# A fused decoder layer on eight cores: who rounds the weights of the second FFN, and in what order the first transfers go out

## The chip, the cores and the metric

One Trainium2 chip, all 8 cores. Each core runs the same program on its own data; no core waits for another. The time is device microseconds of the slowest core. The kernel before takes 853.83 us, the median of 3 runs (853.14 to 854.0).

## The reference

One decoder layer on 512 tokens of width 1024, in float32:

```
x = x + 0.5 * swiglu(rms_norm(x, ffn1_norm), ffn1_w_gate, ffn1_w_up, ffn1_w_down)
x = x + hybrid_mixer(rms_norm(x, mix_norm), w_in, ...)
x = x + 0.5 * swiglu(rms_norm(x, ffn2_norm), ffn2_w_gate, ffn2_w_up, ffn2_w_down)
return rms_norm(x, final_norm)
```

`swiglu` is `(silu(x @ w_gate) * (x @ w_up)) @ w_down` with a hidden width of 2816; the mixer joins a state space branch and a sparse attention branch. The change touches the start of the first FFN and the second FFN.

## The kernel before

**Tiling.** Each core owns 64 of the 512 tokens. It computes the first FFN and what the mixers need of earlier tokens for a window of 512 tokens (`T`), and everything after the mixers for its own 64 (`OWN`). Activations are kept transposed, features on the partitions, in `KD` = 8 blocks of 128.

**Halves.** Every matrix product is made of float32r operands that are split in two: a high half, the value rounded to float32r, and a low half, the rest. A window product is three matmuls for each block, high x high, low x high and high x low (`window`, lines 1379 to 1381). For the 64 own tokens the two halves of the activations stand beside each other as 128 columns, and one matmul with `wH` and one with `wL` do (`own`, lines 1402 and 1403).

**Panels.** The weights come as 240 panels of 128 x 1024 floats (512 KB), in the order in which the list `STEPS` uses them. SyncE issues all their transfers from one queue (`load`, line 557); a panel that takes over a raw buffer waits until the low half of the buffer's last panel has been made. Then for every panel ScalarE makes the high half `wH` (`split_hi`, line 701), VectorE the low half `wL` by a subtraction (`split_lo`, line 975), and TensorE uses both. The two split functions are called up to a step's own panel plus five (`split_ahead`), and ScalarE waits until TensorE has done with the panel that held the split buffer six panels before (`wait_slot`). The exception is `hi_on_dve` (line 248): of the panels of the second FFN (174 to 239), those whose number divides by six have both halves made by VectorE, the high one by `tensor_copy` (line 973). There are eleven of them: 174, 180, ... 234. Two semaphores, `hi_act` and `hi_dve`, with the counts in `HI_COUNT`, tell a reader which high half is there.

**Order.** Each engine runs one program in order, written by a loop over `STEPS`: there is no scheduler. If an instruction waits, everything behind it on that engine waits too.

**The opening.** SyncE issues x as four transfers of two blocks each, with panels between them (lines 559 to 562): x blocks 0 and 1, panel 0, blocks 2 and 3, blocks 4 and 5, panel 1, blocks 6 and 7, panel 2, and so on. ScalarE scales and rounds the blocks to `aH` (line 782) and splits panel 0 behind block 0, panel 1 behind block 3 and panel 2 behind block 5; VectorE follows with `aL` (line 1107) and `wL` in the same order. Then ScalarE squares the eight blocks (line 786) and VectorE adds them up in `sqacc` (line 1114). TensorE multiplies panels 0 and 1 with x (`up1`, steps 0 and 1), and then sums `sqacc` over the partitions with a matmul by `ones` (`sum` 0, line 1419), which needs all eight squares. Two more windows of the first FFN follow at once; the norm is applied to the products.

**The second FFN.** `STEPS` goes by units `u` of 256 hidden features: four `up2` panels, whose product ScalarE moves to `tm` (line 755), `uturn`, a transposition by TensorE (line 1489), and two `down2` panels: six panels for each unit. Of a unit's hidden tile ScalarE makes the SiLU (line 949), VectorE the product `hid2` (line 1333), ScalarE its high half in `hS` (line 769) and VectorE the low one (line 1068). The program of VectorE runs through one unit in this order: three panels' halves, low half of the hidden tile, three panels' halves, `hid2`. ScalarE's has `hS`, three or four high halves, SiLU, two high halves, `tm`.

```python
                if k in (0, 3, 5):
                    split_hi(k // 2 + 1)
...
                    if hi_on_dve(p):
                        wait_slot(dve, p)
                        V.tensor_copy(wH[SPLIT_OF[p]][:, 0:WIDTH[p]], raw[SLOT_OF[p]][:, 0:WIDTH[p]]).then_inc(hi_dve, 1)
```

Of the kernel before, what the change touches and what calls it, by code (L numbers as in the profile page):

```python
# [23 lines left out]
ACT = mybir.ActivationFunctionType  # L24
AX = mybir.AxisListType

P = 128
# [27 lines left out]
FAR = 1.0e30  # L55
SLOT = KD * P
SPLIT_A, SPLIT_B = 4, 2

RAW_SLOTS = [(4, None, None), (1, ("logit", PAIRS - 1), "queries"), (5, ("pv", 1), "attention"), (1, ("own", "gs1", 3), "own"),
             (1, ("att", KD // 2 - 1, 1), "values"), (8, ("x", XB - 1), "window"), (1, ("y", G - 1), "decays"),  # L60
# [104 lines left out]
PANEL, AUX, N_PANELS, N_AUX = {}, {}, 0, 0  # L165
# [6 lines left out]
TOK0, FFN2 = PANEL[("tok", CH - 1)], PANEL[("up2", 0, 0)]  # L172
# [38 lines left out]
SPLIT_OF, SPLIT_BEFORE, _slots, _last = [], [], deque(range(SPLIT_A)), {}  # L211
# [16 lines left out]
SLOT_OF, BEFORE, FREED, _slots, _last, _new = [], [], [], deque(), {}, 0  # L228
# [16 lines left out]
LAP = [SLOT_OF[:n].count(SLOT_OF[n]) for n in range(N_PANELS)]  # L245


def hi_on_dve(p):

    return p >= FFN2 and p % 6 == 0  # L250


HI_COUNT = []
for _n in range(N_PANELS):
    HI_COUNT.append(1 + sum(hi_on_dve(q) == hi_on_dve(_n) for q in range(_n)))

WIDTH = [SLOT] * N_PANELS
for _s in STEPS:
    if _s[0] == "down1":
# [50 lines left out]
def build_layer(nc, x, w, const, outT):  # L310
    ctx = ExitStack()
    with ctx:
# [10 lines left out]
        raw = [sb(f"raw{i}", [SLOT]) for i in range(RAW_SLOTS[0][0])]  # L323
        wH = [sb(f"wH{i}", [SLOT], F32R) for i in range(SPLIT_A)]
# [3 lines left out]
        ident, upper, ones, fold2 = sb("ident", [P]), sb("upper", [P]), sb("ones", [P]), sb("fold2", [2, OWN])  # L328
# [109 lines left out]
        bank = [ent(nc.psum_tensor(f"bank{i}", [P, 512], F32)) for i in range(8)]  # L438

        def sem(name):  # L440
            return ent(nc.semaphore(name))

        raw_ready = [sem(f"raw_ready{i}") for i in range(len(FREED))]
        hi_act, hi_dve, lo_done, panel_done, aux_done, tok_done = [sem(n) for n in (
            "hi_act", "hi_dve", "lo_done", "panel_done", "aux_done", "tok_done")]
        x_loaded = [sem(f"x_loaded{i}") for i in range(4)]
        gains_loaded, const_loaded, const_made = sem("gains_loaded"), sem("const_loaded"), sem("const_made")
        ahi_done, alo_done, sq_done, sqacc_done, x_done = [sem(n) for n in (
# [43 lines left out]
        def wait_lo(eng, p):  # L492
            eng.wait_ge(lo_done, p + 1)

        def wait_hi(eng, p):
            eng.wait_ge(hi_dve if hi_on_dve(p) else hi_act, HI_COUNT[p])

        def wait_slot(eng, p):

            eng.wait_ge(raw_ready[SLOT_OF[p]], (LAP[p] + 1) * 16)  # L500
            if SPLIT_BEFORE[p] is not None:
                eng.wait_ge(panel_done, SPLIT_BEFORE[p] + 1)
            elif p >= MIX_FREE:

                eng.wait_ge(panel_done, MIX_FREE)
# [39 lines left out]
        @block.sync  # L545
        def _(sp):
            def load(p):
                if BEFORE[p] is not None:

                    wait_lo(sp, BEFORE[p])  # L550
                elif FREED[SLOT_OF[p]] == MIX[-1] and (SLOT_OF[p] - FIRST_WINDOW) // 2 < KD // 2 - 1:

                    sp.wait_ge(window_used, (SLOT_OF[p] - FIRST_WINDOW) // 2 + 1)
                elif FREED[SLOT_OF[p]]:

                    wait_product(sp, FREED[SLOT_OF[p]])
                sp.dma_start(raw[SLOT_OF[p]][:, 0:WIDTH[p]], w[p, :, 0:WIDTH[p]]).then_inc(raw_ready[SLOT_OF[p]], 16)

            for k in range(4):
                sp.dma_start(xT[:, 2 * k:2 * k + 2], x[:, 2 * k:2 * k + 2]).then_inc(x_loaded[k], 16)  # L560
                if k in (0, 2):
                    load(k // 2)
            for p in range(2, N_PANELS):
                load(p)
            for c in range(2):
                sp.wait_ge(out_ready, c + 1)
                sp.dma_start(outT[:, 4 * c:4 * c + 4], x3[:, 4 * c:4 * c + 4]).then_inc(out_sent, 16)
            sp.wait_ge(out_sent, 32)
# [121 lines left out]
        def _(act):  # L690
            A = nc.scalar.activation
            state = {"split": 0}

            def split_hi(upto):

                while state["split"] < upto:
                    p = state["split"]
                    state["split"] += 1
                    if not hi_on_dve(p):
                        wait_slot(act, p)  # L700
                        A(wH[SPLIT_OF[p]][:, 0:WIDTH[p]], raw[SLOT_OF[p]][:, 0:WIDTH[p]], ACT.Copy).then_inc(hi_act, 1)  # L701

            def silu_before(i):

# [74 lines left out]
            for k in range(KD):  # L779
                if k % 2 == 0:  # L780
                    act.wait_ge(x_loaded[k // 2], 16)
                A(aH[:, k], xT[:, k], ACT.Copy, scale=gains[:, 0, k:k + 1]).then_inc(ahi_done, 1)
                if k in (0, 3, 5):
                    split_hi(k // 2 + 1)
            for k in range(KD):
                A(xsq[:, k], xT[:, k], ACT.Square).then_inc(sq_done, 1)
            done = 0
            for step in STEPS:
# [22 lines left out]
                elif kind == "down1" and step[1] % 3 == 2:  # L811
                    n = step[1] // 3
# [46 lines left out]
                elif kind in ("B", "x"):  # L859
                    n = CONVS.index(step)  # L860
# [99 lines left out]
        def _(dve):  # L960
            V = nc.vector
# [4 lines left out]
            def split_lo(upto):  # L966

                while state["split"] < upto:
                    p = state["split"]
                    state["split"] += 1  # L970
                    if hi_on_dve(p):
                        wait_slot(dve, p)
                        V.tensor_copy(wH[SPLIT_OF[p]][:, 0:WIDTH[p]], raw[SLOT_OF[p]][:, 0:WIDTH[p]]).then_inc(hi_dve, 1)  # L973
                    wait_hi(dve, p)
                    V.tensor_tensor(wL[SPLIT_OF[p]][:, 0:WIDTH[p]], raw[SLOT_OF[p]][:, 0:WIDTH[p]],  # L975
                                    wH[SPLIT_OF[p]][:, 0:WIDTH[p]].bitcast(F32), ALU.subtract).then_inc(lo_done, 1)
# [128 lines left out]
            for k in range(KD):  # L1105
                dve.wait_ge(ahi_done, k + 1)
                STT(aL[:, k], xT[:, k], gains[:, 0, k:k + 1], aH[:, k].bitcast(F32), ALU.mult, ALU.subtract)\
                    .then_inc(alo_done, 1)
                if k in (0, 3, 5):
                    split_lo(k // 2 + 1)  # L1110
            for k in range(1, KD):
                dve.wait_ge(sq_done, k + 1)
                dve.wait_ge(sqacc_done, k)
# [3 lines left out]
            for step in STEPS:  # L1117
# [18 lines left out]
                elif kind == "down1" and step[1] % 3 == 2:  # L1136
                    n = step[1] // 3
# [74 lines left out]
                elif kind in ("B", "x"):  # L1212
                    n = CONVS.index(step)
# [14 lines left out]
                elif kind == "xtr":  # L1228

                    k = step[1]  # L1230
# [42 lines left out]
                elif kind == "logit":  # L1273
                    b = step[1]
                    n = b % 2
# [80 lines left out]
        def _(pe):  # L1356
            mm = nc.tensor.matmul
# [48 lines left out]
            def flat(ap):  # L1406
                return ap.rearrange("p a q -> p (a q)")

            for step in STEPS:
                kind = step[0]  # L1410
                k = step[1] if len(step) > 1 else 0
# [14 lines left out]
                elif kind == "down1":  # L1426
                    n, e = k // 3, k % 3
# [54 lines left out]
                elif kind in ("turn", "aturn", "sturn", "oturn", "uturn", "dturn"):  # L1482

                    n = TURNS.index(step)
# [3 lines left out]
                    for j in range(4):  # L1488
                        ins = mm(out[:, j * w_:(j + 1) * w_], tm[n % TM_RING][:, j * P:(j + 1) * P], fold,  # L1489
                                 start=True, stop=True)  # L1490
# [6 lines left out]
                elif kind == "cs":  # L1497

                    pe.wait_ge(a_ready, 1)
                    n = CH * HEADS  # L1500
# [8 lines left out]
                elif kind == "xtr":  # L1509
                    n = CONVS.index(("x", k))  # L1510
# [41 lines left out]
                elif kind == "ptr":  # L1552

                    pe.wait_ge(Dn_done, k + 1)
                    for c in range(CH):
                        ins = mm(out[:, c * P:(c + 1) * P], lg[k % 2][:, c * P:(c + 1) * P], Dn[k % 2][:],  # L1556
                                 start=True, stop=True)
                    ins.then_inc(aux_done, 1)
                elif kind == "pv":
                    pe.wait_ge(pT_done, 4 * k + 4)  # L1560
                    for b in range(4):
                        for c in range(CH):
                            ins = mm(out[:, b * P:(b + 1) * P], tokT[:, c, k * P:(k + 1) * P], pT[b][:, c],  # L1563
                                     start=c == 0, stop=c == CH - 1)
# [99 lines left out]
```

## Time and profile before

| | us |
|---|---|
| median of 3 runs | 853.83 |
| lowest, highest | 853.14, 854.0 |
| the profiled execution's own time | 852.96 |
| its span, core 6, the slowest | 851.2 |
| spans of all cores | 846.0 to 851.2 |
| busy on core 6: TensorE, VectorE, ScalarE, GpSimd | 785.3, 517.0, 409.3, 112.0 |

The profile is of one execution. A span runs from a core's first instruction to its last; the execution's own time has some 1.8 us around it. Times in the rows count from the start of the core's span. PE is TensorE, PEld its weight loads, DVE is VectorE, ACT is ScalarE, POOL is GpSimd and SP is SyncE, with a q for their queues' instructions. A row of a timeline has the start, the duration, the engine, the line of the kernel, the operation, the tiles it writes and reads, how many such instructions were merged (x3), and in brackets the idle time of the engine before it and who ended it. Durations of neighbours overlap a little, so the pitch from start to start is what a stream of them costs. A row of a stretch has its bounds and length, then for PE, PEld, DVE, ACT and POOL the busy us with the number of instructions, then the clock granted to TensorE as a share of full speed, the mean busy share of the DMA engines, and GB/s.

### The profile page before, as it was taken

How to read it: one execution, taken by the hardware profiler on the slowest of the kernel's cores; microseconds unless marked ns; L12 is line 12 of the kernel's file. 1: busy time of each engine (PE TensorE's matmuls, PEld its weight loads, DVE VectorE, ACT ScalarE, POOL GpSimd, SP SyncE). 2: the span in 40 equal slices, each digit the busy share in tenths (PEclk: the TensorE clock that was granted, in tenths of full speed). 3: DMA queues.
4: the chain of work that ended last, by engine and by line, in shares of the span. 5: the costliest groups of instructions: out<-in, count | busy, mean ns of one | idle time of the engine just before them, and what ended most of it. 6: DMA issues, size and time to landing. Idle time of an engine off the chain costs nothing.

```text
span 851.2 us, 9580 instructions; the slowest of 8 cores (846.0 to 851.2 us)
## 1 busy us (share of the span) xinstructions
PE 785.3 (92%) x3560; PEld 626.3 (74%) x3560; DVE 517.0 (61%) x664; ACT 409.3 (48%) x539; POOL 112.0 (13%) x134
## 2 busy tenths in 40 slices
PE   2999999999999999999998988979889989879995
PEld 1788888888888888888876766857778767667664
DVE  2743333333333333344868999878657677889994
ACT  3632222222222222224426655677568666677773
POOL 3122222212222000001400110210020030000000
PEclk9899999999999999999999999989999998989998
DMA  7332233222222223323534355444324879999950
GB/s 222 105 123 80 95 99 99 99 99 85 89 93 82 98 94 96 104 67 119 171 103 147 128 163 158 150 144 148 125 99 152 271 232 336 334 322 339 328 182 13
DMA packets 35806, 127.54 MB, mean 150 GB/s; under 512 B 4192, under 2 KB 4512, under 8 KB 35760
## 3 DMA queue, kind: packets, MB, share of 16 engines
q1 hardware_dynamic: 35424, 126.80, 45.3%
q8 instruction: 29, 0.48, 0.2%
q0 software_dynamic: 192, 0.11, 0.2%
q14 instruction: 17, 0.14, 0.1%
q10 hardware_dynamic: 144, 0.02, 0.0%
HBM read 126.64 MB, written 0.26 MB: 149 GB/s over the span
## 4 chain that ended last, share of the span: by engine, by line
PE 61%; DVE 27%; ACT 5%; issue 4%; DMA 2%; SPq 0%; POOL 0%; ACTq 0%; DVEq 0%
PE bank L1379 17%; PE bank L1380 17%; PE bank L1381 17%; DVE wL L975 15%; ACT wH L701 3%; DVE yc L1010 2%; PE bank L1402 2%; PE bank L1403 2%; DMA raw<-w 2%; DVE score L996 1%; DVE top L995 1%; PE bank L1489 1%; PE bank L1563 1%; PE bank L1556 1%; DVE wH L973 1%
## 5 line engine op out<-in xcount | busy, mean ns | idle before, releaser
L975 DVE TENSOR_TENSOR wL<-raw,wH 128x1024 fp32r<-128x1024 f32 (+2 forms) x240 | 293.1, 1242 | 212.4 <-ACT wH L701 211.1
L701 ACT ACTIVATE wH<-raw 128x1024 fp32r<-128x1024 f32 (+2 forms) x229 | 230.8, 1037 | 76.4 <-PE bank L1381 62.1
L1379 PE MATMUL bank<-aH,wH 128*128 128x512 f32 (+1 forms) x568 | 230.5, 406 | 21.9 <-DVE wL L975 16.1
L1380 PE MATMUL bank<-aL,wH 128*128 128x512 f32 (+1 forms) x568 | 225.3, 397 | 0.0
L1381 PE MATMUL bank<-aH,wL 128*128 128x512 f32 (+1 forms) x568 | 225.3, 397 | 0.0
L1379 PEld LDWEIGHTS bank<-aH,wH 128*128 128x128 f32 x568 | 110.0, 194 | 51.6 <-DVE wL L975 10.5
L1380 PEld LDWEIGHTS bank<-aL,wH 128*128 128x128 f32 x568 | 109.9, 193 | 26.2 <-issue 2.2
L1381 PEld LDWEIGHTS bank<-aH,wL 128*128 128x128 f32 x568 | 109.7, 193 | 25.2
L1402 PE MATMUL bank<-wH,aS 128*128 128x512 f32 x176 | 74.2, 422 | 4.4 <-issue 2.8
L1403 PE MATMUL bank<-wL,aS 128*128 128x512 f32 x176 | 71.6, 407 | 0.0
L1380 PE MATMUL bank<-hL,wH 128*128 128x512 f32 x176 | 69.8, 396 | 0.0
L1379 PE MATMUL bank<-hH,wH 128*128 128x512 f32 x176 | 69.8, 396 | 0.0
L1381 PE MATMUL bank<-hH,wL 128*128 128x512 f32 x176 | 69.8, 396 | 0.0
L765 ACT ACTIVATE hH<-hid 128x512 fp32r<-128x512 f32 x22 | 13.9, 632 | 113.2 <-POOL hid L617 113.2
L617 POOL TENSOR_TENSOR hid<-gate_a,up_s 128x512 f32<-128x512 f32 x22 | 28.4, 1291 | 188.3 <-DVE up_s L981 160.3
L1402 PEld LDWEIGHTS bank<-wH,aS 128*128 128x128 f32 x176 | 34.5, 196 | 17.1 <-issue 10.2
L1489 PEld LDWEIGHTS bank<-fold,tm 128*128 128x128 f32 x240 | 32.2, 199 | 12.2 <-issue 10.1
L761 ACT ACTIVATE gate_a<-gate_s 128x512 f32<-128x512 f32 x22 | 13.9, 632 | 56.3 <-DVE gate_s L981 56.3
L1403 PEld LDWEIGHTS bank<-wL,aS 128*128 128x128 f32 x176 | 34.6, 197 | 6.8
L981 DVE TENSOR_TENSOR up_s<-bank,rstd 128x512 f32<-128x512 f32 x22 | 15.2, 691 | 40.2 <-PE bank L1381 40.2
L1489 PE MATMUL bank<-fold,tm 128*128 128x64 f32 (+1 forms) x240 | 31.7, 278 | 8.3 <-ACT tm L755 8.2
L1380 PEld LDWEIGHTS bank<-hL,wH 128*128 128x128 f32 x176 | 33.1, 188 | 8.1
(256 smaller groups left out, 877.3 us busy)
## 6 DMA issues: line engine op xcount, KB each, us to landing
raw<-w SPq DMA_DIRECT2D x221, 512.0 KB, 4.4
raw<-w SPq DMA_DIRECT2D x16, 448.0 KB, 3.1
xT<-xT_in SPq DMA_DIRECT2D x4, 512.0 KB, 12.6
raw<-w SPq DMA_DIRECT2D x2, 444.0 KB, 3.0
raw<-w SPq DMA_DIRECT2D x1, 296.0 KB, 2.5
outT<-xsk SPq DMA_DIRECT2D x2, 128.0 KB, 1.8
convc<-convc POOLq DMA_DIRECT2D x1, 60.0 KB, 8.3
gains<-gains ACTq DMA_DIRECT2D x1, 16.0 KB, 6.2
```

The costliest lines, as they stand in the source:

```text
L617: gp.tensor_tensor(hid[:], gate_a[:], up_s[:], ALU.mult).then_inc(hid_done, 1)
L701: A(wH[SPLIT_OF[p]][:, 0:WIDTH[p]], raw[SLOT_OF[p]][:, 0:WIDTH[p]], ACT.Copy).then_inc(hi_act, 1)
L761: A(gate_a[:], gate_s[:], ACT.Silu).then_inc(silu_done, 1)
L975: V.tensor_tensor(wL[SPLIT_OF[p]][:, 0:WIDTH[p]], raw[SLOT_OF[p]][:, 0:WIDTH[p]], wH[SPLIT_OF[p]][:, 0:WIDTH[p]].bitcast(F32), ALU.subtrac ...
L981: return V.tensor_tensor(dst, out_of(step)[:, 0:cols.stop - cols.start], rstd[:, cols], ALU.mult)
L1010: chain.link(STT(y, xp[n % 2][:, k:k + T], convc[:, blk, k:k + 1], y, ALU.mult, ALU.add))
L1379: mm(out, h, rh(b), start=first and b == 0, stop=False)
L1380: mm(out, h, rl_(b), start=False, stop=False)
L1381: ins = mm(out, l, rh(b), start=False, stop=last and b == blocks - 1)
L1402: mm(out, halves[:, 2 * k + b], wH[SPLIT_OF[p]][:, cols], start=k == 0 and b == 0, stop=False)
L1403: ins = mm(out, halves[:, 2 * k + b], wL[SPLIT_OF[p]][:, cols], start=False, stop=k == k_last and b == 1)
L1489: ins = mm(out[:, j * w_:(j + 1) * w_], tm[n % TM_RING][:, j * P:(j + 1) * P], fold, start=True, stop=True)
```

## The change

ScalarE makes the high half of every panel, with one semaphore `hi_done`; the eleven copies on VectorE are gone. SyncE issues all four transfers of x ahead of panel 1, with only panel 0 between them, and ScalarE and VectorE split panels 1 and 2 behind the eight blocks of x rather than between them. TensorE issues 28 matmuls of 128 x 128 by 128 columns of `ones` into a bank that nothing else uses yet, before the first step.

```diff
+WARM = 28
...
-def hi_on_dve(p):
-
-    return p >= FFN2 and p % 6 == 0
-
-
-HI_COUNT = []
-for _n in range(N_PANELS):
-    HI_COUNT.append(1 + sum(hi_on_dve(q) == hi_on_dve(_n) for q in range(_n)))
...
         def wait_hi(eng, p):
-            eng.wait_ge(hi_dve if hi_on_dve(p) else hi_act, HI_COUNT[p])
+            eng.wait_ge(hi_done, p + 1)
...
             for k in range(4):
                 sp.dma_start(xT[:, 2 * k:2 * k + 2], x[:, 2 * k:2 * k + 2]).then_inc(x_loaded[k], 16)
-                if k in (0, 2):
-                    load(k // 2)
-            for p in range(2, N_PANELS):
+                if k == 0:
+                    load(0)
+            for p in range(1, N_PANELS):
                 load(p)
...
-                    if not hi_on_dve(p):
-                        wait_slot(act, p)
-                        A(wH[SPLIT_OF[p]][:, 0:WIDTH[p]], raw[SLOT_OF[p]][:, 0:WIDTH[p]], ACT.Copy).then_inc(hi_act, 1)
+                    wait_slot(act, p)
+                    A(wH[SPLIT_OF[p]][:, 0:WIDTH[p]], raw[SLOT_OF[p]][:, 0:WIDTH[p]], ACT.Copy).then_inc(hi_done, 1)
...
                 A(aH[:, k], xT[:, k], ACT.Copy, scale=gains[:, 0, k:k + 1]).then_inc(ahi_done, 1)
-                if k in (0, 3, 5):
-                    split_hi(k // 2 + 1)
+                if k == 0:
+                    split_hi(1)
+            split_hi(3)
...
-                    if hi_on_dve(p):
-                        wait_slot(dve, p)
-                        V.tensor_copy(wH[SPLIT_OF[p]][:, 0:WIDTH[p]], raw[SLOT_OF[p]][:, 0:WIDTH[p]]).then_inc(hi_dve, 1)
...
-                if k in (0, 3, 5):
-                    split_lo(k // 2 + 1)
+                if k == 0:
+                    split_lo(1)
+            split_lo(3)
...
+            pe.wait_ge(const_made, 1)
+            for _ in range(WARM):
+                mm(bank[7][:, 0:P], ones[:], ones[:], start=True, stop=True)
+
             for step in STEPS:
```

## Rows read from the trace of the kernel before

**Rows 1.** The spans of two cores and their mean granted clock

```profile
core 3: 846.0 us, clock 0.966
...
core 6: 851.2 us, clock 0.964
```

**Rows 2.** The column sum on TensorE, core 6, then core 3

```profile
32.00 1.02 PE L1419 MATMUL bank<-sqacc,ones 128*128 128x512 f32 x2
...
27.21 1.02 PE L1419 MATMUL bank<-sqacc,ones 128*128 128x512 f32 x2
```

**Rows 3.** Timeline of ScalarE in the opening, core 6: start, us, engine, line, operation

```profile
18.68 1.06 ACT L701 ACTIVATE wH<-raw 128x1024 fp32r<-128x1024 f32 x1 [5.72 <-DMA raw<-w]
19.64 1.32 ACT L782 ACTIVATE aH<-xT,gains 128x512 fp32r<-128x512 f32 x2
21.22 1.06 ACT L701 ACTIVATE wH<-raw 128x1024 fp32r<-128x1024 f32 x1 [0.26 <-DMA raw<-w]
```

**Rows 4.** Third and fourth transfer of x, core 6, with us to landing

```profile
2.17 0.61 SPq L560 DMA_DIRECT2D xT<-xT_in  x1
...
xT<-xT_in SPq DMA_DIRECT2D x1, 512.0 KB, 15.3
...
3.96 0.86 SPq L560 DMA_DIRECT2D xT<-xT_in  x1
...
xT<-xT_in SPq DMA_DIRECT2D x1, 512.0 KB, 16.0
```

**Rows 5.** Timeline of TensorE and VectorE in the opening, core 6

```profile
10.48 0.80 PE L1379 MATMUL bank<-aH,wH 128*128 128x512 f32 x1 [10.48 <-DVE wL L975]
...
21.71 0.80 PE L1379 MATMUL bank<-aH,wH 128*128 128x512 f32 x1 [5.86 <-DVE aL L1107]
...
25.57 4.67 DVE L1114 TENSOR_TENSOR sqacc<-xsq,sqacc 128x512 f32<-128x512 f32 x6
```

**Rows 6.** Busy time in the loop of the second FFN, core 6

```profile
771.00:829.00 58.00, 54.96 (x246) 39.69 (x246) 57.45 (x67) 44.79 (x61) 0.00 (x0) 0.98 0.84 284
```

**Rows 7.** Timeline of VectorE in the loop of the second FFN, core 6

```profile
788.45 0.28 DVE L1068 TENSOR_TENSOR hS<-rms,hS 128x128 fp32r<-128x128 f32 x1
788.65 0.68 DVE L973 CAST wH<-raw 128x1024 fp32r<-128x1024 f32 x1
789.37 3.50 DVE L975 TENSOR_TENSOR wL<-raw,wH 128x1024 fp32r<-128x1024 f32 x3
792.79 0.28 DVE L1333 TENSOR_TENSOR sqacc<-bank,Dn 128x128 f32<-128x128 f32 x1
...
796.39 0.28 DVE L1068 TENSOR_TENSOR hS<-sqacc,hS 128x128 fp32r<-128x128 f32 x1
```

**Rows 8.** Timeline of ScalarE in the same loop, core 6

```profile
793.10 0.31 ACT L769 ACTIVATE hS<-sqacc 128x128 fp32r<-128x128 f32 x1 [1.89 <-DVE sqacc L1333]
793.32 2.94 ACT L701 ACTIVATE wH<-raw 128x1024 fp32r<-128x1024 f32 x3
796.39 0.28 ACT L949 ACTIVATE Dn<-bank 128x128 f32<-128x128 f32 x1
```

**Rows 9.** Timeline of VectorE as that loop begins, core 6

```profile
768.76 2.36 DVE L975 TENSOR_TENSOR wL<-raw,wH 128x1024 fp32r<-128x1024 f32 x2 [0.35 <-ACT wH L701]
```

**Rows 10.** A late stretch, then the last two high halves, core 6

```profile
820.00:830.00 10.00, 9.44 (x42) 6.47 (x41) 9.93 (x13) 7.20 (x11) 0.00 (x0) 1.00 0.05 18
...
833.01 1.99 ACT L701 ACTIVATE wH<-raw 128x1024 fp32r<-128x1024 f32 x2
```

**Rows 11.** Core 2, third panel on ScalarE, column sum on TensorE

```profile
20.08 1.06 ACT L701 ACTIVATE wH<-raw 128x1024 fp32r<-128x1024 f32 x1 [1.28 <-DMA raw<-w]
...
32.07 1.02 PE L1419 MATMUL bank<-sqacc,ones 128*128 128x512 f32 x2
```

**Rows 12.** Timeline of TensorE, f32 matmuls of 128 columns, core 6

```profile
611.17 3.84 PE L1563 MATMUL bank<-pT,tokT 128*128 128x128 f32 x32 [1.75 <-DVE yv L1267]
```

**Rows 13.** Busy time of each engine in a stretch of the opening, core 6

```profile
22.00:24.00 2.00, 2.00 (x5) 1.53 (x5) 2.00 (x3) 2.00 (x5) 0.00 (x0) 0.50 0.76 262
```

More of the change, by code:

```diff
@@ L443, in build_layer @@
         raw_ready = [sem(f"raw_ready{i}") for i in range(len(FREED))]
-        hi_act, hi_dve, lo_done, panel_done, aux_done, tok_done = [sem(n) for n in (
-            "hi_act", "hi_dve", "lo_done", "panel_done", "aux_done", "tok_done")]
+        hi_done, lo_done, panel_done, aux_done, tok_done = [sem(n) for n in (
+            "hi_done", "lo_done", "panel_done", "aux_done", "tok_done")]
         x_loaded = [sem(f"x_loaded{i}") for i in range(4)]
```

## The prediction, made before the changed kernel was run

> **What bounds the kernel now.** I began with the spans of the cores. The slowest is core 6 at 851.2 us, and core 3 needs 846.0 [rows 1]. The cores run the same program, so the first question is where 5 us of difference come from. The norm's column sum (`sum` 0, line 1419), behind the first two weight panels on TensorE, starts at 32.00 on core 6 and at 27.21 on core 3 [rows 2]. What follows it takes 851.2 - 32.0 = 819.2 us on one and 846.0 - 27.2 = 818.8 on the other: nearly all of the spread is made in the opening, by how late the transfers land. So whatever moves that start on the slowest core moves the whole time by as much.
>
> The timeline of core 6 shows what the opening waits for. ScalarE takes its work in program order. It waits 5.72 us for the second weight panel (18.68), and only then rounds blocks 4 and 5 of x (19.64); then comes the third panel (21.22) [rows 3]. But blocks 4 and 5 had landed at 2.17 + 15.3 = 17.5, and the last pair of x at 3.96 + 16.0 = 20.0 [rows 4]. TensorE, which wants all eight blocks for its first product, sits idle 5.86 us until 21.71, then runs without a pause up to the sum at 32.00. VectorE's six accumulations of squares begin at 25.57 and end at 30.24, so they aren't last today [rows 5]. The order of ScalarE's queue, and behind it the order of the transfers, sets this stage.
>
> Then the second FFN by stage: from 771 to 829 us VectorE is busy 57.45 of 58 us, ScalarE 44.79, and TensorE's clock was granted at 0.98 on the mean [rows 6]. The timeline of VectorE shows the pattern: low half of the hidden tile at 788.45, a CAST of 0.68 at 788.65, three `wL`, the hidden product at 792.79, three more `wL`, and the next low half at 796.39 [rows 7]. That is a period of 796.39 - 788.45 = 7.94 us for six panels, with no idle time at all. ScalarE in the same period has 1.89 us of idle time ahead of `hS`, waiting for VectorE [rows 8]. VectorE sets the pace here.
>
> **The change, part by part.** (1) *Eleven CASTs leave VectorE* (panels 174, 180, ... 234, those from `FFN2` on that divide by six). From the start of the CAST to that of the next `wL` is 789.37 - 788.65 = 0.72 us [rows 7]. Eleven would be 7.9. One of them, for panel 186, isn't on the path: behind it, at 768.76, VectorE idled 0.35 us for a high half of ScalarE [rows 9], so it would only have waited longer. I take ten: **7.2 us**. The others follow in closed ranks (eight in the loop of eight periods, and two ahead of it, where VectorE's queue holds the residual sum and the `rstd2` reciprocal behind them).
>
> (2) *Eleven high halves go to ScalarE.* Three in a row take 2.94 us of which the last is 1.04, so 0.95 each. ScalarE's period of 7.94 minus 1.89 idle is 6.05; with one more it is 7.0. VectorE's becomes 7.94 - 0.72 = 7.22. ScalarE keeps 0.2 us of slack: cost **nothing**, covered by the idle time ahead of `hS`. It also has to be early enough. After `hid2` VectorE has two `wL` to do (2.3 us) before it wants the next panel, while ScalarE makes that one first (0.22 + 0.95). What queues behind the added activation are `tm` and the SiLU; the SiLU starts 796.39 - 792.79 = 3.6 us after `hid2` begins, at most 0.95 later from now on, and VectorE asks for its result at 7.2. If that cover failed, each period would grow by what ScalarE exceeds 7.22.
>
> The waits for a raw slot move with the copy, from VectorE to ScalarE; they cost something only if weights run short. The transfers end early in the stretch 820 to 830 (18 GB/s there), while the last two high halves start at 833.01 [rows 10]. The reserve of about 10 us shrinks by the FFN's 7.2 (the opening moves both alike), to about 3: still covered, but this is what is late next.
>
> (3) *x3 ahead of the second panel.* The bytes are the same and the queue (SP's) too, with one issue moved past one. I give x3 the second panel's landing, just ahead of 18.68, the second panel that of x3, 20.0 [rows 4], and the third its own, just ahead of 21.22, since ScalarE waited for both [rows 3]. ScalarE: blocks 4 and 5 from 17.5 (1.32 for two), blocks 6 and 7 from 18.8 to 20.1, the second high half to 21.1, the third from 21.2 to 22.2, squares from there. VectorE: the third low half ends 1.3 later, 23.5; from then seven accumulations (six took 4.67, so 5.5) end at 29.0. TensorE: block 4 can start a rounding (0.7) and a low half of about the same length after 17.5, at 19.0; from there, the same 32.00 - 21.71 = 10.3 us of matmuls end at 29.3. So there are two paths, 29.0 and 29.3: the accumulation is now level with TensorE. The sum starts at 29.3 and **2.7 us** go. On core 2 the sum starts at 32.07 and the third panel came at 20.08 [rows 11]; by the same steps that gives 20.1 + 1.0 + 1.3 + 5.5 = 27.9, a gain of 4.2: that is the upper end. The lower end is 0, if the shared loads are as late for x as they were for the panel behind it.
>
> (4) *28 matmuls of 128 columns of f32 at the start.* They go out as pairs: 16 such calls of line 1563 are 32 instructions in 3.84 us, 0.12 each [rows 12]. 56 take 6.7 us at that clock and 13.4 at half of it, from the moment that `ones` is filled, the first thing GpSimd does. They end some 8 to 15 us in. The first product could start at 10.48 today [rows 5]. At worst blocks 0 to 3 start 4 or 5 late, and x's next blocks come only at 19.0: cost **0**. Do they give something? In the stretch 22 to 24 the clock was granted at 0.50 [rows 13], the 1.2 GHz level, after TensorE had idled. Warm-up work in the first 10 us does nothing against an idle stretch from about 15 to 19, and without the half clock the sum would still wait for 29.0. Worth 0 to 0.3; I take 0.
>
> **Sum.** 852.96 (the profiled execution's own time) - 2.7 - 7.2 = 843.1. The median of the runs is 853.83, 0.87 above it, so the forecast is **843.9 us**.
>
> A rule against part 2: VectorE copies in 0.72 what ScalarE copies in 0.95 [rows 7, 8]. The Trainium skill (Perfetto Trace Analysis, Optimizing Scalar/DVE Operations) says that of operations either engine can do, VectorE does the one with a performance mode faster, but that with VectorE saturated moving work to ScalarE may pay. By its first half alone the change would cost 11 x (0.95 - 0.72) = 2.5 us; by its second half it pays, and the trace has the saturated case.
>
> **Rivals.** (A) The opening gives nothing, as transfers of eight cores at once land otherwise, or TensorE's half clock lasts longer. For: landings on core 6 are the latest of irregular ones. Against: 17.5 and 18.6 both lie before what ScalarE does today. Time 853.8 - 7.2 = 846.6.
> (B) ScalarE becomes the bound in the second FFN, at half of the gain, a period of 7.6: its slack was 0.2. Time 843.9 + 3.6 = 847.5. Against: its rows add up to 7.0.
> (C) Weights run short at the end: for it the reserve of 3 us and transfers that are never idle; 2 us lost, 845.9.
> (D) All eleven count and the opening gives 4.2: 853.8 - 12.1 = 841.7.
> (E) Slower: the 1.89 us ahead of `hS` are latency, not slack. ScalarE waits there for `hid2`, which waits for its own SiLU; if that loop sets the period, each of eight grows by 0.95, +7.6, less 2.7 and 1.4 for the two CASTs before: 857.3. It decides once a period exceeds 7.94. Against it: VectorE has no idle time in the loop [rows 7].
> (F) Nothing measurable moves, as other stages give it all back: 853.8.
>
> **How the numbers follow.** Chances: forecast 0.58, A 0.12, B 0.12, C 0.06, D 0.05, E 0.04, F 0.03. The range 841.0 to 848.0 holds all but E and F and what lies beyond D and B. This measurement can tell about 0.2% (1.7 us) from no change. Faster 0.93, same 0.03, slower 0.04.
>
> **What would show it.** Right: `sum` 0 on the slowest core at about 29.3, VectorE's period at 7.2 with no idle time, ScalarE's idle ahead of `hS` down to about 0.2, and the last landing before its high half. Wrong: idle of VectorE on `wH` in the loop (B), on a transfer (C), or the sum still at 31 or later (A). If the warm-up runs past 15 us and the first product is late, part 4 failed.

## The result, and the profile after

The changed kernel takes **842.75 us**, the median of 4 runs (841.67 to 844.37), against 853.74 (853.14 to 854.0) of the kernel before: a ratio of 0.9873, with a 95% interval of 0.9846 to 0.9899. The forecast was 843.9. The profiled execution is the one of 844.37 us, the slowest of the four. In some executions of the experiments further down single cores ran at a lower granted clock, which lengthens their stretches and the median by some us. The first view is that of the cores:

```profile
core 6: 842.6 us, clock 0.966
```

Core 6 is again the slowest, 8.6 us below [rows 1]; the median runs differ by 11.0. To see where the time went I cut each core's span at three instructions: the column sum `sum` 0 on TensorE, the last reciprocal of `grms` on VectorE, ahead of which no panel of the second FFN is split, and the last low half of the hidden tile. On core 6 these are, before (the first cut is [rows 2]):

```profile
725.35 0.55 DVE L1039 RECIPROCAL grms<-grms 128x64 f32<-128x64 f32 x1
...
837.22 0.29 DVE L1068 TENSOR_TENSOR hS<-sqacc,hS 128x128 fp32r<-128x128 f32 x1 [0.38 <-ACT hS L769]
```

and after:

```profile
29.20 1.10 PE L1413 MATMUL bank<-sqacc,ones 128*128 128x512 f32 x2 [0.84 <-DVE sqacc L1104]
...
724.23 0.55 DVE L1028 RECIPROCAL grms<-grms 128x64 f32<-128x64 f32 x1
...
828.62 0.29 DVE L1057 TENSOR_TENSOR hS<-sqacc,hS 128x128 fp32r<-128x128 f32 x1 [0.38 <-ACT hS L760]
```

The same cuts on all eight cores, as means, in us:

| | start to sum 0 | middle | second FFN | tail | sum |
|---|---|---|---|---|---|
| before | 30.4 | 693.5 | 111.3 | 14.0 | 849.1 |
| after | 27.3 | 693.6 | 104.5 | 13.9 | 839.2 |
| difference | -3.1 | +0.1 | -6.8 | -0.1 | -9.9 |

Each row is one execution. Both halves of the change show in their own stretch, and nothing of it in the middle. The middle spreads from 691.6 to 695.0 among the cores of one execution, though, which is more than the opening gives. On core 6 the sum came 2.8 us earlier and the middle took 695.0 for 693.4 before, so this core reached the second FFN only 1.1 us earlier. The size of a term of 1 us can therefore be read from its stretch, and hardly from the span.

**The opening**, timeline of TensorE on core 6. The one wait of 5.86 in [rows 5] has become three shorter ones, 3.29, 1.85 and 0.42, and the last ends at 22.47:

```profile
1.05 8.41 PE L1401 MATMUL bank<-ones 128*128 128x128 f32 x56 [1.05 <-POOL epsc L568]
10.52 0.50 PE L1369 MATMUL bank<-aH,wH 128*128 128x512 f32 x1 [1.06 <-DVE wL L964]
...
16.88 0.50 PE L1369 MATMUL bank<-aH,wH 128*128 128x512 f32 x1 [3.29 <-DVE aL L1096]
...
20.39 0.50 PE L1369 MATMUL bank<-aH,wH 128*128 128x512 f32 x1 [1.85 <-DVE aL L1096]
...
22.47 0.50 PE L1369 MATMUL bank<-aH,wH 128*128 128x512 f32 x1 [0.42 <-DVE wL L964]
```

The 56 small matmuls end at 9.5, an early end of the 8 to 15 that I gave them. ScalarE and VectorE in the same stretch, for [rows 3]:

```profile
15.32 1.34 ACT L773 ACTIVATE aH<-xT,gains 128x512 fp32r<-128x512 f32 x2 [4.27 <-DMA xT<-xT_in]
18.83 1.33 ACT L773 ACTIVATE aH<-xT,gains 128x512 fp32r<-128x512 f32 x2 [2.17 <-DMA xT<-xT_in]
20.09 1.06 ACT L692 ACTIVATE wH<-raw 128x1024 fp32r<-128x1024 f32 x1
21.35 1.06 ACT L692 ACTIVATE wH<-raw 128x1024 fp32r<-128x1024 f32 x1 [0.20 <-DMA raw<-w]
22.32 4.26 ACT L778 ACTIVATE xsq<-xT 128x512 f32<-128x512 f32 x8
```

```profile
23.59 0.69 DVE L1104 TENSOR_TENSOR sqacc<-xsq 128x512 f32<-128x512 f32 x1
24.38 4.67 DVE L1104 TENSOR_TENSOR sqacc<-xsq,sqacc 128x512 f32<-128x512 f32 x6
```

ScalarE now waits for x alone, and the last high half starts where I put it (21.35, forecast 21.2). VectorE's seven accumulations end at 29.05 (forecast 29.0), and the bracket of the sum's row above says that it waited 0.84 us for them. TensorE was done before, at 28.4: on this core its matmuls keep the full clock, where [rows 13] had 0.50, the 1.2 GHz level (on cores 0, 3 and 5 a stretch at 0.50 comes after the change too). The windows (bounds, length, busy time with instructions for five engines, granted clock, DMA share, GB/s):

```profile
14.00:16.00 2.00, 0.00 (x0) 0.00 (x0) 0.00 (x0) 0.68 (x2) 0.00 (x0) 1.00 0.87 291
...
22.00:24.00 2.00, 1.57 (x8) 1.26 (x8) 1.97 (x3) 2.00 (x5) 0.00 (x0) 1.00 0.38 96
```

**The second FFN**, VectorE and then ScalarE on core 6, for [rows 7] and [rows 8]:

```profile
791.41 0.28 DVE L1057 TENSOR_TENSOR hS<-sqacc,hS 128x128 fp32r<-128x128 f32 x1
791.61 3.49 DVE L964 TENSOR_TENSOR wL<-raw,wH 128x1024 fp32r<-128x1024 f32 x3
795.02 0.28 DVE L1323 TENSOR_TENSOR rms<-bank,Dn 128x128 f32<-128x128 f32 x1
...
798.63 0.28 DVE L1057 TENSOR_TENSOR hS<-rms,hS 128x128 fp32r<-128x128 f32 x1
```

```profile
802.55 0.31 ACT L760 ACTIVATE hS<-sqacc 128x128 fp32r<-128x128 f32 x1 [0.47 <-DVE sqacc L1323]
802.77 3.89 ACT L692 ACTIVATE wH<-raw 128x1024 fp32r<-128x1024 f32 x4
```

The period is 798.63 - 791.41 = 7.22, still without idle time on VectorE, and ScalarE keeps 0.47 of idle time ahead of `hS`. Of the reserve of weights, for [rows 10]:

```profile
818.00:824.00 6.00, 5.81 (x34) 4.79 (x33) 6.00 (x8) 4.88 (x7) 0.00 (x0) 1.00 0.02 8
```

```profile
824.41 1.99 ACT L692 ACTIVATE wH<-raw 128x1024 fp32r<-128x1024 f32 x2
```

8 GB/s over 6 us are 48 KB, the end of one panel. In windows of 0.5 us the last bytes of it move from 819.0 to 819.5, and its high half starts at 824.41 + 0.95 = 825.4. Over 5 us are left.

**Where the loop begins** there is something that I had not read. On core 0, VectorE's timeline before:

```profile
763.28 0.28 DVE L1333 TENSOR_TENSOR sqacc<-bank,Dn 128x128 f32<-128x128 f32 x1
763.48 0.68 DVE L973 CAST wH<-raw 128x1024 fp32r<-128x1024 f32 x1
764.20 2.36 DVE L975 TENSOR_TENSOR wL<-raw,wH 128x1024 fp32r<-128x1024 f32 x2
...
771.42 0.28 DVE L1068 TENSOR_TENSOR hS<-rms,hS 128x128 fp32r<-128x128 f32 x1
```

after, VectorE, and ScalarE beside it:

```profile
758.03 0.28 DVE L1323 TENSOR_TENSOR sqacc<-bank,Dn 128x128 f32<-128x128 f32 x1
758.96 1.23 DVE L964 TENSOR_TENSOR wL<-raw,wH 128x1024 fp32r<-128x1024 f32 x1 [0.64 <-ACT wH L692]
760.68 1.23 DVE L964 TENSOR_TENSOR wL<-raw,wH 128x1024 fp32r<-128x1024 f32 x1 [0.49 <-ACT wH L692]
...
766.76 0.29 DVE L1057 TENSOR_TENSOR hS<-rms,hS 128x128 fp32r<-128x128 f32 x1
```

```profile
756.40 1.28 ACT L941 ACT_TABLE_LOAD   x1
...
757.87 1.05 ACT L692 ACTIVATE wH<-raw 128x1024 fp32r<-128x1024 f32 x1
```

This is panel 186, whose copy I had counted at nothing. From the first `hid2` to the second low half of the hidden tile the stretch took 8.14 us and now takes 8.73. ScalarE comes out of a load of its function table (`ACT_TABLE_LOAD`, 1.28 us) and has one more copy ahead of `tm` and `hS`, so VectorE waits 0.64 + 0.49 = 1.13 us for high halves where it used to copy for 0.72. That move costs 0.6 us.

### The profile page after: what moved, and what is told of

The parts are those of the page before. It is cut to its first block, busy times and chain, and to the rows that moved or that the text cites. A ratio compares the mean times of both kernels' runs of the same rounds, so it can differ in the third digit from the quotient of the medians.

```text
span 842.6 us, 9692 instructions; the slowest of 8 cores (837.8 to 842.6 us)
## 1 busy us (share of the span) xinstructions
PE 788.3 (94%) x3616; PEld 633.7 (75%) x3616; DVE 509.3 (60%) x653; ACT 418.6 (50%) x550; POOL 112.0 (13%) x134
## 4 chain that ended last, share of the span: by engine, by line
PE 59%; DVE 29%; ACT 5%; issue 4%; DMA 2%; SPq 0%; POOL 0%; DVEq 0%; ACTq 0%
DVE wL L964 17%; PE bank L1369 17%; PE bank L1370 16%; PE bank L1371 16%; ACT wH L692 3%; DVE yc L999 3%; DMA raw<-w 2%; PE bank L1392 2%; PE bank L1393 2%; DVE score L985 1%; DVE top L984 1%; PE bank L1483 1%; PE bank L1557 1%; DVE xw L1228 1%; DVE yc L1000 1%
## 5 line engine op out<-in xcount | busy, mean ns | idle before, releaser
L692 ACT ACTIVATE wH<-raw 128x1024 fp32r<-128x1024 f32 (+2 forms) x240 | 241.3, 1039 | 73.9 <-PE bank L1371 63.0
L1370 PE MATMUL bank<-aL,wH 128*128 128x512 f32 (+1 forms) x568 | 223.0, 393 | 0.0
L1371 PE MATMUL bank<-aH,wL 128*128 128x512 f32 (+1 forms) x568 | 222.9, 392 | 0.0
L756 ACT ACTIVATE hH<-hid 128x512 fp32r<-128x512 f32 x22 | 13.9, 632 | 113.0 <-POOL hid L609 113.0
L609 POOL TENSOR_TENSOR hid<-gate_a,up_s 128x512 f32<-128x512 f32 x22 | 28.4, 1291 | 185.5 <-DVE up_s L970 160.1
L752 ACT ACTIVATE gate_a<-gate_s 128x512 f32<-128x512 f32 x22 | 13.9, 632 | 56.5 <-DVE gate_s L970 56.5
L1369 PEld LDWEIGHTS bank<-hH,wH 128*128 128x128 f32 x176 | 33.1, 188 | 8.1
L1371 PEld LDWEIGHTS bank<-hH,wL 128*128 128x128 f32 x176 | 33.1, 188 | 8.1
```

What stands on the lines that cost most here:

```text
L609: gp.tensor_tensor(hid[:], gate_a[:], up_s[:], ALU.mult).then_inc(hid_done, 1)
L752: A(gate_a[:], gate_s[:], ACT.Silu).then_inc(silu_done, 1)
L1369: mm(out, h, rh(b), start=first and b == 0, stop=False)
L1370: mm(out, h, rl_(b), start=False, stop=False)
L1371: ins = mm(out, l, rh(b), start=False, stop=last and b == blocks - 1)
```

## The experiments

For each experiment the table has the ratio of its time to the kernel before, and the stretches of its profiled execution. These are means over all cores but those whose second FFN was longer at a lower granted clock (6 and 7 in e4 and e12, 2 and 3 in e7, and 0, 1, 4 and 5 in e9):

| | ratio to before, 95% | to sum 0 | middle | second FFN |
|---|---|---|---|---|
| e1 high halves alone | 0.9911 (0.9875 to 0.9947) | 29.7 | 694.2 | 104.4 |
| e2 x first alone | 0.9943 (0.9913 to 0.9974) | 27.0 | 693.6 | 111.2 |
| e3 small matmuls alone | 0.9973 (0.9942 to 1.0004) | 30.5 | 693.2 | 111.2 |
| e4 after without small matmuls | 0.9889 (0.9835 to 0.9944) | 26.8 | 693.4 | 104.5 |
| e5 eleven copies twice | 0.9939 (0.9919 to 0.9959) | 26.8 | 693.6 | 110.6 |
| e10 half of each twice | 0.9902 (0.9887 to 0.9917) | 27.7 | 693.0 | 106.1 |
| e6 squares in the gaps | 0.9901 (0.9881 to 0.9921) | 27.2 | 693.9 | 104.4 |
| e7 e6 without small matmuls | 0.9887 (0.9870 to 0.9904) | 27.3 | 694.0 | 104.4 |
| e8 e6, a low half in six by GpSimd | 0.9978 (0.9963 to 0.9993) | 27.5 | 693.3 | 111.9 |
| e9 the same, another one in six | 0.9976 (0.9964 to 0.9987) | 27.5 | 693.4 | 112.0 |
| e11 after, panel 186 back on VectorE | 0.9888 (0.9836 to 0.9939) | 27.0 | 693.2 | 103.9 |
| e12 e11 with e6 | 0.9898 (0.9859 to 0.9936) | 27.1 | 693.6 | 103.8 |

**The three parts alone.** e1 takes the edit of `split_hi`, `split_lo` and `wait_hi` only; e2 the order of x, of the issues and of the splits; e3 the small matmuls; e4 is the kernel after without

```diff
-            pe.wait_ge(const_made, 1)
-            for _ in range(WARM):
-                mm(bank[7][:, 0:P], ones[:], ones[:], start=True, stop=True)
```

> Only the eleven high halves move to ScalarE; the opening is that of the kernel before. My theory: VectorE's loop of six panels falls from 7.94 to 7.21 us and the eleven copies give 6.5 to 7.9 us, so 846 to 847.5 against 853.8. Rival (the opening gave most of the gain, the loop little): 850 or more. Rival (slot waits moved to ScalarE cost something as soon as the transfers run late): a gain under 5 us with VectorE idle on wH in the loop.

> Only the order of the opening is changed (x ahead of the second panel, panels 1 and 2 split behind the eight blocks); no small matmuls, the eleven copies stay on VectorE. My theory: the column sum starts 2 to 3 us sooner on the slowest core, 850.5 to 852 against 853.8. TensorE goes back to its lower clock in the gap before block 4 and ends the second product after the last accumulation, so that it and not VectorE is last at the sum. Rival (the order gives nothing, the small matmuls do): 853 to 854.

> Only the 28 small matmuls are added to the kernel before. My theory: blocks 0 to 3 run at the high clock from 10.5 us, but then TensorE waits for blocks 4 and 5 behind the second panel, longer than 4 us on the late cores, and the clock falls again: within 0.7 us of 853.8. Rival (the clock holds over the gap, and the twelve matmuls behind it run at 0.23 instead of 0.43 us): 1.5 to 2.5 us faster.

> The changed kernel without the small matmuls. My theory in the prediction: they are worth 0 to 0.3 us, 842.8 to 843.1. Rival, from the trace of the changed kernel, where TensorE kept the full clock over gaps of 3.3 and 1.9 us and then waited 0.8 us for the last accumulation: without them the twelve to fifteen matmuls behind the gap run at half the clock, 2 to 3 us longer less the 0.8 of waiting, so 844 to 845.

The second FFN takes 104.4 with e1's edit and 111.2 without it; the sum starts at 27.0 with e2's and at about 30 without it. The small matmuls move neither by more than executions differ. Two terms in two stretches, and they add up: 849.1 - 3.4 - 6.9 = 838.8 for the mean core, against 839.2 of the kernel after.

The expectation of e2 missed in one point: TensorE isn't last there and its granted clock isn't low. Of e4 the theory came true and its rival did not, as the sum comes no later. The sum of core 6 in e2:

```profile
28.74 1.10 PE L1421 MATMUL bank<-sqacc,ones 128*128 128x512 f32 x2 [0.88 <-DVE sqacc L1116]
```

The granted clock in windows of 2 us over the first 34 us shows why. In the kernel before, and in e1 and e3, a stretch at 0.50 comes between 16 and 30 us on every core, 24 of 24. With x first and no small matmuls (e2, e4, e7) it comes on 2 cores of 24, both of e7. With x first and the small matmuls (after, e5, e6, e8 to e12) it comes on 32 of 64, as on core 5 of the kernel after:

```profile
12.00:14.00 2.00, 2.00 (x6) 1.62 (x5) 1.26 (x2) 0.34 (x2) 0.00 (x0) 0.50 1.01 382
```

So it was the order of x that went together with the full clock behind the pause. TensorE's longest wait in this stretch was 1.8 to 6.7 us with the old order and at most 2.3 with x first and no small matmuls, but its length alone does not sort the cores: in the kernel after, core 6 waited 3.29 us and kept 1.00, and core 0 waited 1.88 and fell to 0.50. The small matmuls make the first twelve matmuls faster: they start 0.23 to 0.24 us apart on seven cores of the kernel after, while in e4 the first six to twelve start 0.43 apart. The granted clock does not show this: on core 6 of e4 it is 1.00 from 10 to 12 us, where they start 0.43 apart. TensorE then waits for x all the same, and on half of the cores the low level comes too.

**ScalarE's slack.** e5 makes the high half of the eleven panels a second time, e10 half of it:

```diff
+                    if p >= FFN2 and p % 6 == 0:
+                        A(wH[SPLIT_OF[p]][:, 0:WIDTH[p]], raw[SLOT_OF[p]][:, 0:WIDTH[p]], ACT.Copy)\
+                            .then_inc(extra_done, 1)
+                        act.wait_ge(extra_done, (p - FFN2) // 6 + 1)
```

> The changed kernel, with the high half of each of the eleven panels made twice by ScalarE (0.95 us and a wait of about 0.15 more in each period of the loop). In the trace of the changed kernel ScalarE is idle 0.47 us ahead of hS in a period of 7.21. My theory (slack, then ScalarE is the bound): the period becomes 7.21 + 1.1 - 0.47 = 7.8, VectorE idles on wH, and the stretch behind the column sum grows by 8 x 0.6 = 5, to 817. Rival (the waits ahead of hS are latency of the loop hid2, hS, SiLU): the period grows by the whole 1.1 to 8.3, and 820 or more.

> The kernel after with half of the high half (512 of 1024 columns) of the eleven panels made a second time by ScalarE, some 0.5 us each; the result is the same. Theory 'ScalarE had 0.47 us of slack in the period of 7.21, and is the bound beyond it' (e5, with 0.95 more, had a period of 7.72, 0.5 longer): the period stays at 7.2 to 7.3, the idle time of ScalarE ahead of hS goes to nearly nothing, and the mean of what follows the column sum is about 812.0, as in the kernel after; the ratio is that of the kernel after, 0.987 to 0.990. Rival 'any addition to ScalarE's loop lengthens it by its own length' (the latency of the ring hid2, hS, SiLU): the period is 7.7, the part behind the sum 816, the ratio about 0.993.

VectorE in e5, core 6:

```profile
777.51 0.28 DVE L1062 TENSOR_TENSOR hS<-sqacc,hS 128x128 fp32r<-128x128 f32 x1
778.22 3.50 DVE L969 TENSOR_TENSOR wL<-raw,wH 128x1024 fp32r<-128x1024 f32 x3 [0.42 <-ACT wH L697]
...
785.24 0.28 DVE L1062 TENSOR_TENSOR hS<-rms,hS 128x128 fp32r<-128x128 f32 x1
```

The period is 7.73, VectorE waits for `wH`, and ScalarE has no idle time: it is the bound. The 0.95 to 1.1 us that were added came to 0.5, and the rest was slack. The stretch grew by 6.1, of which the loop's eight periods explain 4.1; I had expected 5 in all. In e10, core 3:

```profile
777.55 0.28 DVE L1062 TENSOR_TENSOR hS<-sqacc,hS 128x128 fp32r<-128x128 f32 x1
...
784.84 0.28 DVE L1062 TENSOR_TENSOR hS<-rms,hS 128x128 fp32r<-128x128 f32 x1
```

```profile
783.36 0.62 ACT L694 ACTIVATE wH<-raw 128x512 fp32r<-128x512 f32 x1
784.02 2.96 ACT L697 ACTIVATE wH<-raw 128x1024 fp32r<-128x1024 f32 x3
```

The period is 7.29 with 784.02 - 783.36 = 0.66 added, and ScalarE's rows of this period have no idle time in brackets: its own work is 7.29 - 0.66 = 6.63, and the slack was 7.22 - 6.63 = 0.59. A ring of latencies would have added the full 0.66 to 7.22; that rival (E of the prediction) is out. The stretch as a whole grew by 1.6, of which the loop explains 0.6. The rest arises ahead of it, 0.7 of it at the start of the loop, where VectorE now waits 1.32 us for ScalarE instead of 0.65 (core 3 of e10, core 6 after); I had expected nothing there.

**The squares.** In the kernel after, seven cores of eight wait at the sum for VectorE's accumulation, 0.83 to 1.72 us. e6 squares blocks of x while ScalarE waits for the next ones, and VectorE adds them there:

```diff
+                for b in {3: range(4), 5: range(4, 6)}.get(k, ()):
+                    A(xsq[:, b], xT[:, b], ACT.Square).then_inc(sq_done, 1)
             split_hi(3)
-            for k in range(KD):
+            for k in range(6, KD):
                 A(xsq[:, k], xT[:, k], ACT.Square).then_inc(sq_done, 1)
```

> The changed kernel, with the squares of blocks 0 to 3 and of 4 and 5 made and added while both engines wait for the next pair of x, and only blocks 6 and 7 behind the panels. My theory (the accumulation on VectorE is what the column sum waits for, 0.8 to 1.7 us in the changed kernel, and TensorE keeps its full clock): the wait at the sum goes, the sum starts 0.8 to 1.2 us sooner, 841.6 to 842.2. Rival (the added work on ScalarE and VectorE delays the rounding of blocks 4 to 7 as much): no change.

> As the last one, without the 28 small matmuls. With the accumulation out of the way TensorE itself is last at the sum, so this is where its clock would count. My theory from the run without them (full clock from about 14 us on, gaps of 1 to 2 us): nothing is lost, within 0.5 us of the last one. Rival (they hold the clock): the sum 1 to 2.5 us later than with them.

The wait is gone and the sum starts no earlier, 27.2 and 27.3 for 27.3. It is the rival of e6's expectation that the rows bear out: the squares are not all in the gap. On core 7 ScalarE rounds the last pair of x, after the change and then in e6:

```profile
14.22 1.34 ACT L773 ACTIVATE aH<-xT,gains 128x512 fp32r<-128x512 f32 x2 [0.54 <-DMA xT<-xT_in]
```

```profile
15.68 1.14 ACT L777 ACTIVATE xsq<-xT 128x512 f32<-128x512 f32 x2
16.72 1.32 ACT L773 ACTIVATE aH<-xT,gains 128x512 fp32r<-128x512 f32 x2
```

In the kernel after, ScalarE waits for this pair on all eight cores; in e6 it comes straight out of the squares on six, and in e7 on five. On the mean of eight cores the rounding starts at 16.5 in the kernel after, 17.2 in e6 and 17.5 in e7, and the sum 10.8, 10.0 and 9.8 us behind it: what is won behind the rounding is lost ahead of it. How much of the later start is a later landing, these executions can't tell. The low clock adds to it on single cores: core 6 of e6 spent 6.8 of its first 34 us on it, by the same windows.

**A low half to GpSimd.** VectorE is the bound of the second FFN, so e8 gives seven of its low halves (panels 187, 193, ... 223) to GpSimd, idle there, and e9 seven others (189, 195, ... 225):

```diff
+                    if lo_on_pool(p):
+                        wait_hi(pool, p)
+                        gp.tensor_tensor(wL[SPLIT_OF[p]][:, 0:WIDTH[p]], raw[SLOT_OF[p]][:, 0:WIDTH[p]],
+                                         wH[SPLIT_OF[p]][:, 0:WIDTH[p]].bitcast(F32), ALU.subtract).then_inc(lo_pool, 1)
```

> The kernel with the squares in the gaps, and in seven periods of the second FFN the low half of one panel of six (187, 193, ... 223) made by GpSimd, at about 1.3 us for 512 columns, so 2.6 us, instead of VectorE (1.14). My theory (VectorE is the bound of the loop, ScalarE next at 6.74): the period falls from 7.21 to 6.7 or 6.8, seven times 0.4 to 0.5, 3 us faster than without, about 839. Rivals: TensorE waits for the late half, since 2.6 us is longer than the lead of the split, and the period doesn't fall or grows; or GpSimd's reads slow VectorE's wL above 1.14.

> The kernel of e8_low_on_gpsimd, with the low half that GpSimd takes moved from the second panel of each six to the fourth, so that it falls behind another instruction of VectorE than the 128 x 128 low half of the hidden tile. Theory 'whatever stands beside it stalls': in e8 the small instruction took 2.49 us for 0.28 while GpSimd's subtraction took 2.40. If GpSimd's subtraction of 2.4 us excludes VectorE's, the instruction that falls beside it now (hid2, or a wL of 1.14) is the long one, by about 2.2 us, and the small low half of the hidden tile is back at 0.28; the period of VectorE stays near 8.3 (7.21 - 1.14 + 2.2) and the ratio to the kernel before near 0.998. Rival 'a matter of this one pair': only the small low half, of all VectorE's instructions, is slowed; then the period is 7.21 - 1.14 = 6.1 of VectorE's work, ScalarE's 6.74 is the bound, and the ratio is about 0.984.

The second FFN takes 7.5 us longer than in e6. On core 4 of e8, GpSimd and VectorE:

```profile
774.33 2.40 POOL L620 TENSOR_TENSOR wL<-raw,wH 128x1024 fp32r<-128x1024 f32 x1 [5.89 <-ACT wH L711]
774.39 2.49 DVE L1080 TENSOR_TENSOR hS<-sqacc,hS 128x128 fp32r<-128x128 f32 x1
```

The small low half of the hidden tile takes 2.49 us for 0.28. VectorE saves 1.14 and loses 2.21 each time, 7 x 1.07 = 7.5, the whole of the difference. e8's expectation had a faster loop, a late half for TensorE, or a `wL` of VectorE above 1.14 us, but not this stall, so e9 asked whether it belongs to this pair of instructions. On core 0 of e9, GpSimd and then VectorE:

```profile
772.79 3.47 POOL L620 TENSOR_TENSOR wL<-raw,wH 128x1024 fp32r<-128x1024 f32 x1 [4.61 <-ACT wH L711]
```

```profile
770.52 3.48 DVE L987 TENSOR_TENSOR wL<-raw,wH 128x1024 fp32r<-128x1024 f32 x3
773.93 0.28 DVE L1351 TENSOR_TENSOR sqacc<-bank,Dn 128x128 f32<-128x128 f32 x1
774.13 4.35 DVE L987 TENSOR_TENSOR wL<-raw,wH 128x1024 fp32r<-128x1024 f32 x2
```

GpSimd's subtraction comes while a `wL` runs and takes 3.47, 1.07 more, up to that `wL`'s end and then its own 2.40. `hid2`, which reads one input from a `bank`, runs beside it in its usual 0.28. The next `wL`, with both inputs in SBUF, is the long one (4.35 for two that take 2.35). It is not this pair: each waits for the other, whichever came first. The Trainium skill (SBUF — State Buffer, SBUF: two separate sides) states this as an exclusive lock on a pair of ports that the two engines share: a GpSimd operation that reads SBUF and a VectorE operation with two inputs in SBUF exclude each other for the whole instruction. The trace agrees, with 2.49 for 0.28.

**Panel 186.** e11 gives this one copy back to VectorE, e12 does so on top of e6:

```diff
+                    if p == ON_DVE:
+                        wait_slot(dve, p)
+                        V.tensor_copy(wH[SPLIT_OF[p]][:, 0:WIDTH[p]], raw[SLOT_OF[p]][:, 0:WIDTH[p]]).then_inc(hi_dve, 1)
                     wait_hi(dve, p)
```

> The kernel after, with the high half of one panel, 186, made by VectorE again; the ten others stay on ScalarE. In the kernel after VectorE waits there twice for ScalarE's high halves, 0.64 and 0.49 us, just behind ScalarE's table load; before it did not wait there on most cores. Theory 'the eleventh copy costs 0.6 us where ScalarE is behind its table load': from the first hid2 to the second low half of the hidden tile the stretch took 8.14 us before and 8.73 after on core 0; it goes back to about 8.1, the second FFN as a whole (from the reciprocal grms to the last low half of the hidden tile) from 104.4 to about 103.8, and the time falls by 0.6 us, too little for the ratio to show (0.986 to 0.989). Rival 'the waits come from the transition itself and not from that copy': the stretch keeps its two waits and grows by the copy's 0.7, the second FFN takes 105.1.

> The same panel back on VectorE, and the squares of x made in the gaps of the opening as in e6_squares_in_gaps. If both small terms are real and add up, the column sum comes without a wait of TensorE, the second FFN takes 103.8 on most cores, and the time is 842 to 843 on a quiet chip, a ratio of 0.985 to 0.988, level with the kernel after or 1 us below it. Rival 'landings of the opening decide on the slowest core': only the 103.8 shows, and the ratio cannot be told from that of e11.

Core 0 of e11:

```profile
758.07 0.28 DVE L1334 TENSOR_TENSOR sqacc<-bank,Dn 128x128 f32<-128x128 f32 x1
758.27 0.68 DVE L973 CAST wH<-raw 128x1024 fp32r<-128x1024 f32 x1
758.98 2.36 DVE L975 TENSOR_TENSOR wL<-raw,wH 128x1024 fp32r<-128x1024 f32 x2
...
766.20 0.28 DVE L1068 TENSOR_TENSOR hS<-rms,hS 128x128 fp32r<-128x128 f32 x1
```

No wait, 8.13 us for the stretch, and 103.8 to 103.9 for the second FFN on all eight cores, and on the six of e12. The 0.6 us are shown in their stretch. The total can't show them: the runs of e11 lie at 842.13 to 851.52, their median at 843.07. e11 is level with the kernel after; that it is the faster one by 0.6 rests on the stretch alone.

## Why the prediction was right, and where it was not

**The second FFN, 7.2 forecast, 6.8 measured.** The price of a CAST (0.72) and VectorE as the bound hold: period 7.22 as forecast, eight of them, and two copies ahead. With the ten copies moved and 186 left where it was (e11) the stretch is 111.1 - 103.9 = 7.2 shorter on the six cores without those waits. The step that failed is "One of them, for panel 186, isn't on the path". I read it from core 6, where VectorE idled behind it [rows 9], and took a copy that leaves it for free. That wait was there on two cores of eight (6 and 7, whose second FFN took 111.9 before, the others 111.1). On the six, ten copies gave 7.2 and the eleventh cost 0.6, which makes 6.6; on cores 6 and 7 the old waits went as well, and 7.5 were gained. On all eight the moved copy of 186 cost 0.6 against leaving it on VectorE.

**ScalarE's slack, 0.2 forecast, 0.47 in the bracket and 0.59 by e10.** The mechanism holds and the size was off: "with one more it is 7.0" should have been 6.6. I took as idle only the 1.89 us of the bracket [rows 8]; between the start of the three high halves and the SiLU there are 3.07 us, 0.2 more than the 3 x 0.95 of the copies, and they carry no bracket. The other 0.2 I can't place. Rival B had three times as far to go as I gave it.

**The reserve of weights, 3 us forecast, over 5 measured.** Before, the transfers of core 6 did end where I took them to: by windows of 0.5 us the last bytes move from 822.5 to 823.0. What failed is that I let only the high halves come earlier by the FFN's 7.2. They came 833.01 - 824.41 = 8.6 earlier, but the last bytes came 3.5 earlier as well: a raw slot is free again as soon as its low half is made, and SyncE issued its last panel at 802.5 instead of 806.8. Rival C was further off than I gave it.

**The opening, 2.7 forecast, 3.1 for the mean core and 2.8 for core 6.** The order of ScalarE's work and the accumulation's path came as worked out, 29.05 for 29.0. The step on TensorE missed: "from there, the same 32.00 - 21.71 = 10.3 us of matmuls end at 29.3" carried the low clock of [rows 13] into a new order in which core 6 did not have it, and took the start of block 4 as what sets the end. Block 4 started at 16.88, TensorE waited twice more, and its last 24 matmuls ran from 22.47 at 0.23 apart; it was done at 28.4. Since the other path ended at 29.05, the start of the sum came out right, and by luck as far as this path goes.

**From the opening to the whole time.** "So whatever moves that start on the slowest core moves the whole time by as much" rests on two cores with 819.2 and 818.8 us behind the sum. Core 4 of the same execution has 846.4 - 29.2 = 817.2, and after the change core 6 gave 1.7 of its 2.8 us back in the middle. The step holds for the mean of eight cores and not for one.

**The small matmuls, 0 forecast.** Borne out, within the 0.5 us by which these means differ, by e3 against before (30.5 and 30.4 to the sum) and e4 against after (26.8 and 27.3). My reason, "without the half clock the sum would still wait for 29.0", holds on the seven cores that wait for the accumulation.

**A, D, E, F, and the sum.** The opening gave what was forecast, not nothing and not 4.2 (A, D); ScalarE's ring is no bound (E); e1 and e2 add up (F). The mean span fell by 9.9, exactly the 2.7 + 7.2 of the forecast; that exactness is luck, as the opening gave 0.4 more and the FFN 0.4 less. Against the median of the runs the mean of the spans misses 1.1 us (9.9 for 11.0). The middle's lottery among eight cores, 691.6 to 695.0, is wide enough for it; what sets that spread in the middle stays open.

## What to carry to other kernels

Cut the span at a few instructions that all versions share and compare stretch by stretch over all cores: here the second FFN repeats to about 0.2 us among undisturbed cores while the whole varies by some us, and a change of 0.6 us can be told in it; the opening, which hangs on when transfers land, spreads by 4 us. Before you count a moved instruction as free, look at the wait that should cover it on every core, and at the one place in the loop where the receiving engine is already late (here behind a table load). Work is moved from VectorE to ScalarE at its price; to GpSimd it is not, as long as both read their two inputs from SBUF.

## What the hardware showed that I had not expected

VectorE and GpSimd exclude one another for the whole of an instruction of two SBUF inputs: 0.28 became 2.49 us, and 2.40 became 3.47 the other way round. And small matmuls ahead of the work, which sped up its first matmuls from 0.43 to 0.23 us apart (at a granted clock that reads 1.00 in both), did not keep the full clock for what came later: the 0.50 level came on 32 of 64 cores with them and on 2 of 24 without them, x first in both. Why it comes on one core and not on its neighbour was not settled.
